# The output projections and MLPs of a two-layer decoder step as seven half-size block products in place of eight

## The chip, the cores and the metric

One core of a Trainium2 chip runs the whole program: one inference step of a two-layer decoder for a prompt of 1024 tokens and 8 sample tokens, all in fp32 inputs and outputs. The metric is device time in microseconds, the median of three runs.

## The reference, cut to what matters

The change touches the second half of each layer: the mixer's output projection, the residual, a norm and a squared-ReLU MLP.

```python
def sq_relu_mlp(x, w_up, w_down):
    h = jax.nn.relu(x @ w_up)
    return (h * h) @ w_down
...
        hp = hp + yp            # yp ends in "@ w_out", 1024 x 1024
        hp = hp + sq_relu_mlp(rms_norm(hp, norm_mlp[layer]), w_up[layer], w_down[layer])
```

The model width is 1024 and the MLP's 4096; the same is done for the sample tokens, which the kernel carries as 8 more columns beside the prompt's 1024.

## The kernel before, in words

Activations lie with features on the 128 partitions and tokens along the row: a tensor of width 1024 is 8 tiles (k = 0 to 7) of 128 x 1032. A matrix product is made exact enough by splitting each operand into a rounded part (hi) and a rest (lo), both of the type fp32r, and adding three products: hi x hi, hi x lo, lo x hi. TensorE (PE) runs them.

The unit of work is 128 output features: 8 k-tiles x 3 terms x 3 column chunks of 344, 72 matmuls (`unit_matmuls`, with `product_parts` at line 546). Units alternate between two slots of weight buffers and PSUM banks. For each unit SyncE (SP) loads 512 KB of weights (`load_unit`), GpSimd (POOL) splits them into hi and lo by eight 128x256 instructions (`split`, lines 535 and 538), and VectorE (DVE) evacuates the three banks. A unit's weights are split while the unit before it runs.

A layer's second half is two joined stages. `phase_out` makes hi and lo of the mixer's output (line 2155 on ScalarE (ACT), line 2165 on DVE), runs 8 units of the projection and adds each to the residual (`add_unit`, line 2190); behind each added tile ACT and DVE make the tile times the norm's gain as hi and lo (lines 574 and 580) and sum the squares (lines 588 and 596). `phase_mlp` takes the 4096 hidden features in four groups of 8 tiles. Eight up units are rectified and scaled out of PSUM by DVE (line 2303), squared and rounded by ACT (2275, 2277), and DVE subtracts the rounded part (2294); eight down units then add into the residual. So a layer has 8 + 64 units. The mean of squares is a small product with ones (line 641), then a reciprocal on DVE (626) and a square root on ACT (613). Loops over units are hardware loops. In a joined stage each engine goes from one part to the next without a barrier; every engine works its own queue in the written order, and what an instruction waits for holds up all behind it.

Layer 0's MLP is joined to the next projection (`phase_in1`), whose first unit uses the same slots; layer 1's is joined to `phase_final`, which turns the residual by PE transposes (line 2384) and stores it. The stages ahead of `phase_out` already load and split its first weight units.

Of the kernel before, what the change touches and what calls it, by code (L numbers as in the profile page):

```python
# [28 lines left out]
P = 128  # L29
D = 1024  # L30
# [98 lines left out]
class Machine:  # L129


    def __init__(self, ctx, nc, ins, outs):
# [127 lines left out]
        self.page_in = [signal(f"page_in{b}") for b in range(B)]  # L260

# [66 lines left out]
def place_in(m, layer):  # L328
# [27 lines left out]
    m.sq = [m.keys[:, 0, N * i:N * i + N] for i in range(2)]  # L356
# [40 lines left out]


def place_mlp(m):

    m.h_hi, m.h_lo = m.x_hi, m.x_lo
    m.x_hi, m.x_lo = m.next_hi, m.next_lo
# [148 lines left out]
def unit_matmuls(pe, m, slot, j, x_hi, x_lo, ready=None):  # L551
# [4 lines left out]
    for k in range(KT):  # L556
        if ready:
            ready(k)
        last = product_parts(m.nc, banks, m.w_hi[:, slot, k, :], m.w_lo[:, slot, k, :], x_hi[:, k], x_lo[:, k],
                             k == 0, k == KT - 1)  # L560
# [23 lines left out]
def square_tile(act, m, k, before=0):  # L584

    if k >= 3:
        act.wait_ge(m.sq_used.sem, m.sq_used.at(before * (KT - 1) + k - 2))
    m.nc.scalar.activation(m.sq[k % 2] if k else m.inv_rms[:], m.resid[:, k, :], ACT.Square).then_inc(m.sq_done.sem, 1)  # L588


def add_square(dve, m, k, before=0):

    dve.wait_ge(m.sq_done.sem, m.sq_done.at(before * KT + k + 1))
    if k:
        dve.drain()  # L595
        m.nc.vector.tensor_tensor(m.inv_rms[:], m.inv_rms[:], m.sq[k % 2], ALU.add).then_inc(m.sq_used.sem, 1)


# [6 lines left out]


def last_tile_act(act, m, gain):

    act.wait_ge(m.set_free.sem, m.set_free.at(2))
    scaled_tile(act, m, m.x_hi, gain, KT - 1)  # L610
    square_tile(act, m, KT - 1)
    act.wait_ge(m.mean_set.sem, m.mean_set.at(1))
    m.nc.scalar.activation(m.inv_rms[:], m.inv_rms[:], ACT.Sqrt).then_inc(m.inv_done.sem, 1)


def last_tile_dve(dve, m, gain):

    low_tile(dve, m, m.x_hi, m.x_lo, gain, KT - 1)
    add_square(dve, m, KT - 1)
    for c in range(CHUNKS):  # L620
        dve.wait_ge(m.ssq_done.sem, m.ssq_done.at(c + 1))
        ins = m.nc.vector.tensor_scalar(m.inv_rms[:, token_cols(c)], m.ps[6 + c % 2][:, 0:CH], 1.0 / D, EPS, ALU.mult, ALU.add)
        if c == 0:
            ins.then_inc(m.mean_part.sem, 1)
    dve.drain()
    m.nc.vector.reciprocal(m.inv_rms[:], m.inv_rms[:]).then_inc(m.mean_set.sem, 1)
    dve.wait_ge(m.inv_done.sem, m.inv_done.at(1))


def first_units(pe, m):  # L630
# [14 lines left out]
    unit_matmuls(pe, m, 0, 0, m.x_hi, m.x_lo, ready=ready)  # L645
# [10 lines left out]


def tile_final(eng, m, u):

    eng.wait_ge(m.set_free.sem, m.set_free.at(u + 3))  # L660
# [146 lines left out]
def phase_in0(m):  # L807
# [40 lines left out]
    with m.block() as block:  # L848

        @block.gpsimd  # L850
        def _(pool):
# [14 lines left out]
            for u in range(1, units + 1):  # L866
# [11 lines left out]
        def _(sp):  # L878
# [53 lines left out]
            for slot in range(2):  # L932
                load_unit(sp, m, slot, units // 2, w_out[:, :, slot * P:slot * P + P])
# [859 lines left out]
def phase_ml_chunks(m):  # L1793
# [16 lines left out]
    with m.block() as block:  # L1810
# [164 lines left out]
        def _(pool):  # L1975
# [26 lines left out]
            split_unit(pool, m, 1, 0)  # L2002
# [117 lines left out]
def phase_out(m, w_name, layer):  # L2120

    nc = m.nc
    w = m.ins[w_name].rearrange("(k p) n -> p k n", p=P)
# [1446 lines left out]
```

## Time and profile before

| | |
|---|---|
| runs, us | 2664.03, 2677.51, 2669.23; median 2669.23 |
| profiled execution: span, us | 2668.4 (first to last instruction) |
| profiled execution: its own time | not listed apart from the three runs; the median is 0.8 us over the span |
| instructions | 43114 |
| DMA, mean over the span | 71 GB/s |
| output projection and MLP, layer 0 | 443.36 to 1265.73 us of the span |
| the same, layer 1 | 1823.52 to 2645.36 us |

The profile names an instruction by line, engine, operation, and output <- inputs. PE is the matmul stream and PEld the weight loads that run beside it. Matmul records overlap, since each lasts until its drain: read a matmul's price from the distance of two starts, not from a record's length. A granted clock of 1.00 is 2.4 GHz.

### The profile page before, as it was taken

What the parts mean: (1) busy time and instruction counts of PE and PEld (TensorE: products, weight loads), DVE (VectorE), ACT (ScalarE), POOL (GpSimd) and SP (SyncE); (2) the same over time, 40 slices, a digit from 0 to 9 for tenths busy, and PEclk for the clock granted to TensorE, in tenths of its full rate; (3) what the DMA queues carried; (4) which work ended last, traced back from release to release, by engine and by line L of the source; (5) the groups of instructions that cost most, each with busy time, mean ns of one, the idle gap of its engine ahead of it and who ended that gap; (6) DMA issues with size and microseconds to landing.
All of it is one profiled execution on the core that took longest, in us unless ns stands there. A gap on an engine that the chain in (4) does not pass through costs nothing. (4 is left out here: it accounts for less than half of the span.)

```text
span 2668.4 us, 43114 instructions
## 1 busy us (share of the span) xinstructions
PE 2570.7 (96%) x16337; PEld 2452.9 (92%) x16337; DVE 1108.2 (42%) x2407; ACT 563.6 (21%) x1011; POOL 1201.0 (45%) x1526
## 2 busy tenths in 40 slices
PE   7999999999999999999898997999999999999998
PEld 7999978999999999999857985878999999999998
DVE  6968676342121121123359987653421121121223
ACT  3010253120010010111034554443120010110112
POOL 5444233655455565556402411002655465554552
PEclk9999999999999999999978997999999999999999
DMA  7535555111111111111302235102111111111111
GB/s 211 104 79 96 158 140 163 40 48 48 47 48 48 41 45 47 47 47 40 124 13 88 88 88 190 57 1 96 48 48 48 48 46 49 40 47 47 47 47 71
DMA packets 291412, 188.43 MB, mean 71 GB/s; under 512 B 41031, under 2 KB 281291, under 8 KB 290523
## 3 DMA queue, kind: packets, MB, share of 16 engines
q1 hardware_dynamic: 265642, 178.54, 22.1%
q10 hardware_dynamic: 25648, 8.32, 2.5%
q8 instruction: 71, 1.16, 0.2%
q14 instruction: 51, 0.41, 0.1%
HBM read 151.84 MB, written 34.98 MB: 70 GB/s over the span
## 5 line engine op out<-in xcount | busy, mean ns | idle before, releaser
L535 POOL TENSOR_TENSOR w_hi<-w_raw,ones 128x256 fp32r<-128x256 f32 x720 | 621.8, 895 | 1233.1 <-PE ps L546 1121.4
L538 POOL TENSOR_TENSOR w_lo<-w_raw,w_hi 128x256 fp32r<-128x256 f32 x720 | 535.3, 774 | 25.9 <-issue 0.5
L546 PE MATMUL ps<-out_x_hi,w_hi 128*128 128x344 f32 x1920 | 409.0, 321 | 6.9 <-DVE out_x_lo L2165 6.9
L546 PE MATMUL ps<-next_hi,w_hi 128*128 128x344 f32 x1920 | 413.2, 324 | 0.8 <-DVE proj L3097 0.8
L546 PE MATMUL ps<-next_lo,w_hi 128*128 128x344 f32 x1920 | 408.5, 321 | 0.0
L546 PE MATMUL ps<-out_x_lo,w_hi 128*128 128x344 f32 x1920 | 408.5, 321 | 0.0
L546 PE MATMUL ps<-next_hi,w_lo 128*128 128x344 f32 x1920 | 406.7, 320 | 0.0
L546 PE MATMUL ps<-out_x_hi,w_lo 128*128 128x344 f32 x1920 | 406.2, 320 | 0.0
L2190 DVE TENSOR_TENSOR resid<-ps,resid 128x344 f32 (+1 forms) x240 | 108.8, 508 | 706.0 <-PE ps L546 706.0
L546 PEld LDWEIGHTS ps<-out_x_hi,w_hi 128*128 128x128 f32 x1920 | 324.4, 189 | 7.2 <-issue 7.2
L546 PEld LDWEIGHTS ps<-out_x_lo,w_hi 128*128 128x128 f32 x1920 | 326.1, 190 | 0.0
L546 PEld LDWEIGHTS ps<-next_lo,w_hi 128*128 128x128 f32 x1920 | 326.0, 190 | 0.0
L546 PEld LDWEIGHTS ps<-next_hi,w_hi 128*128 128x128 f32 x1920 | 323.3, 189 | 2.1 <-issue 1.2
L546 PEld LDWEIGHTS ps<-next_hi,w_lo 128*128 128x128 f32 x1920 | 321.3, 188 | 0.0
L546 PEld LDWEIGHTS ps<-out_x_hi,w_lo 128*128 128x128 f32 x1920 | 320.7, 188 | 0.0
L2303 DVE SCALAR_TENSOR_TENSOR relu<-ps,inv_rms 128x344 f32<-128x344 f32 x192 | 87.1, 509 | 522.8 <-PE ps L546 520.5
L2275 ACT ACTIVATE relu<-relu 128x1032 f32<-128x1032 f32 x64 | 68.4, 1068 | 1099.8 <-DVE relu L2303 1099.8
L546 PE MATMUL ps<-in_x_hi,w_hi 128*128 128x344 f32 x480 | 114.9, 349 | 11.1 <-POOL w_lo L538 4.8
L546 PE MATMUL ps<-in_x_lo,w_hi 128*128 128x344 f32 x480 | 103.7, 325 | 0.0
L546 PE MATMUL ps<-in_x_hi,w_lo 128*128 128x344 f32 x480 | 103.5, 325 | 0.0
L546 PEld LDWEIGHTS ps<-in_x_hi,w_hi 128*128 128x128 f32 x480 | 82.5, 195 | 19.6 <-issue 14.5
L2294 DVE TENSOR_TENSOR out_x_lo<-relu,out_x_hi 128x1032 f32 (+1 forms) x64 | 90.0, 1406 | 19.3 <-issue 13.0
(561 smaller groups left out, 2645.2 us busy)
## 6 DMA issues: line engine op xcount, KB each, us to landing
w_raw<-in_w_up SPq DMA_DIRECT2D x64, 512.0 KB, 4.0
w_raw<-in_w_down SPq DMA_DIRECT2D x64, 512.0 KB, 3.7
w_raw<-in_w_in SPq DMA_DIRECT2D x36, 512.0 KB, 4.5
resid_spill<-resid SPq DMA_DIRECT2D x2, 4128.0 KB, 13.4
ml_inputs<-in_ring SPq DMA_DIRECT2D x16, 516.0 KB, 3.0
resid<-resid_spill SPq DMA_DIRECT2D x4, 2064.0 KB, 9.9
w_raw<-in_w_out SPq DMA_DIRECT2D x16, 512.0 KB, 4.1
keys<-in_cache_k SPq DMA_DIRECT2D x64, 128.0 KB, 2.0
```

Of the source, the lines that this page charges most:

```text
L535: m.nc.gpsimd.tensor_tensor(parts(hi[:, k]), x[:, k], one, ALU.mult)
L538: last = m.nc.gpsimd.tensor_tensor(parts(lo[:, k]), x[:, k], hi[:, k], ALU.subtract)
L546: ins = nc.tensor.matmul(out[c], parts(w), parts(x[:, token_cols(c)]), start=first and n == 0, stop=last and n == 2)
L2190: last = nc.vector.tensor_tensor(x, m.ps[3 * slot + c][:, 0:CH], x, ALU.add)
L2275: nc.scalar.activation(m.relu[slot], m.relu[slot], ACT.Square)
L2294: nc.vector.tensor_tensor(flat(parts(m.h_lo[:, bass.ds(u, 1), :])), m.relu[slot], flat(m.h_hi[:, bass.ds(u, 1), :]), ALU.subtract).then_in ...
L2303: last = nc.vector.scalar_tensor_tensor(m.relu[slot][:, token_cols(c)], m.ps[3 * slot + c][:, 0:CH], 0.0, m.inv_rms[:, token_cols(c)], ALU ...
```

## The change

`phase_out` and `phase_mlp` become one stage, written as nine stretches of one 1024 x 1024 x 1032 product each: stretch 0 is the output projection, stretches 1, 3, 5, 7 are the four groups' up products ("up") and 2, 4, 6, 8 their down products ("down"). Each product is cut in halves three ways: output tiles (i = 0, 1), k-tiles (j) and tokens (t), 516 columns to a half. Eight half-size block products would make it; Strassen's scheme makes it with seven, numbered as in the table `ORDER`. `W_TERMS` has the weight blocks (i, j) that a product's weight is the sum or difference of, `X_TERMS` the same for the operand blocks (j, t), and `C_TERMS` the output blocks (i, t) to which the result is added or from which it is subtracted. Five of the seven weights and five of the seven operands are sums.

A product has 4 steps, one for each of its output tiles, and a step is 4 k-tiles x 3 terms x 2 quarters of 258 columns: 24 matmuls into one of four PSUM bank pairs. A stretch is 28 steps, a layer 252; all loops are written out. Per step:

- POOL adds the two weight blocks (128x512) two steps ahead, and subtracts the rounded sum to make the lo part. Where the weight is a single block, POOL does nothing and DVE makes the lo part from the loaded tile.
- ACT rounds the step's weight (hi) three steps ahead.
- DVE adds the step's result into one or two blocks of 516 columns. In an up stretch the target is a hidden tile in SBUF, first filled by an ACT copy; the squared ReLU is then done from SBUF.
- The operand of a product is formed ahead, at the steps of `FORMED_AT`, by DVE (sum of blocks), ACT (hi) and DVE (lo). The norm's gain is applied while the first up's operands are formed. Those seven operands are also stored to DRAM, and the later ups load them back (2064 KB each, hi and lo) into four operand slots instead of forming them.
- Weights are loaded as tiles of 256 KB, each as soon as its last reader in the stretch before is done; all of a stretch's tiles have one place each.
- The sums of squares for the norm run in steps 20 to 32 of the layer, the reciprocal at step 38.

The stages ahead no longer split weights for the projection. The next stage reads its k-tiles in the order 0, 4, 1, 5, 2, 6, 3, 7, since the two halves of the output are finished together. The diff, cut to the core (steps of the queues; semaphores' totals, address helpers and the norm's ends are left out):

```diff
...
+ORDER = (2, 4, 1, 5, 7, 6, 3)
+W_TERMS = {2: ((1, 0), ALU.add, (1, 1)), 4: ((1, 1),), 1: ((0, 0), ALU.add, (1, 1)), 5: ((0, 0), ALU.add, (0, 1)),
+           7: ((0, 1), ALU.subtract, (1, 1)), 6: ((1, 0), ALU.subtract, (0, 0)), 3: ((0, 0),)}
+X_TERMS = {2: ((0, 0),), 4: ((1, 0), ALU.subtract, (0, 0)), 1: ((0, 0), ALU.add, (1, 1)), 5: ((1, 1),),
+           7: ((1, 0), ALU.add, (1, 1)), 6: ((0, 0), ALU.add, (0, 1)), 3: ((0, 1), ALU.subtract, (1, 1))}
+C_TERMS = {2: ((1, 0, ALU.add), (1, 1, ALU.subtract)), 4: ((0, 0, ALU.add), (1, 0, ALU.add)),
+           1: ((0, 0, ALU.add), (1, 1, ALU.add)), 5: ((0, 0, ALU.subtract), (0, 1, ALU.add)), 7: ((0, 0, ALU.add),),
+           6: ((1, 1, ALU.add),), 3: ((0, 1, ALU.add), (1, 1, ALU.add))}
+FIRST_TERMS = {2: ((1, 0), (1, 1)), 4: ((0, 0),), 5: ((0, 1),)}
+PARTS_OF = 4 * len(ORDER)
+STRETCHES = 1 + 2 * FF_GROUPS
+STEPS = STRETCHES * PARTS_OF
+HALF = N // 2
+QTR = N // 4
+HK = KT // 2
+FORMED_AT = (-8, -6, 2, 4, 8, 12, 16)
+FORMED_FIRST = (-3, -1, 2, 4, 8, 12, 16)
+FORMED_UP = (-8, -7, 2, 4, 8, 12, 16)
...
+def place_mlp(m):
+
+    m.left.close()
+    m.right.close()
+    m.ops = m.tile(m.left, "operands", [P, 4, 2, HK, HALF])
+    m.op_sum = m.tile(m.left, "operand_sums", [P, 2, HK, HALF])
+    m.w_tiles = m.tile(m.right, "weight_tiles", [P, KT, KT, P], side="right")
...
+    def formed_at(e):
+        pi = op_parts(e)[0]
+        at = (FORMED_FIRST, FORMED_UP)[pi] if pi < 2 else FORMED_AT
+        return pi * PARTS_OF + at[e % len(ORDER)]
...
+                if product == 7:
+                    sp.wait_ge(m.w_summed.sem, m.w_summed.at(sums_before(f) + 1))
+                    sp.wait_ge(m.w_lo_copied.sem, m.w_lo_copied.at(copies_before(f)))
+                    tile_in(pi + 1, 4 + q, 1)
+                    tile_in(pi + 1, q, 1)
...
+            for c in (6, 7):
+                for j in range(2):
+                    tile_in(0, c, j)
+            sp.dma_start(resid[:, HK:], m.spill[:, HK:]).then_inc(m.dma_a.sem, 16)
...
+                e = t // 4 + 3
+                if t > 0 and t % 4 == 0 and e in operands and is_loaded(e):
+                    slot, i = (e + 1) % 4, e % len(ORDER)
+                    of = first_x + i
+                    steps_done(sp, t)
...
+                    sp.dma_start(ops[:, slot], m.x_dram[:, i]).then_inc(m.x_in[slot].sem, 16)
...
+                nc.gpsimd.tensor_tensor(w_temp(f), x, y, op).then_inc(m.w_summed.sem, 1)
+
+            def low(f):
+                pool.wait_ge(m.w_hi_set.sem, m.w_hi_set.at(f + 1))
+                nc.gpsimd.tensor_tensor(parts(w_part(m.w_lo, f)), w_temp(f), w_part(m.w_hi, f), ALU.subtract
+                                        ).then_inc(m.w_lo_summed.sem, 1)
+
+            for f in range(-2, STEPS):
+                if f + 2 < STEPS and weight_sum(f + 2):
+                    add_tiles(f + 2)
+                if f >= 0 and weight_sum(f):
+                    low(f)
...
+                steps_done(pool, STEPS - 2)
+                pool.wait_ge(m.w_loaded0.sem, m.w_loaded0.at(32))
+                split(pool, m, m.raw[0], m.w_hi[:, 0], m.w_lo[:, 0]).then_inc(m.w_split.sem, 1)
...
+            def step(s):
+                e, r = s // 4, s % 4
+                if weight_sum(s):
+                    pe.wait_ge(m.w_lo_summed.sem, m.w_lo_summed.at(sums_before(s) + 1))
+                else:
+                    pe.wait_ge(m.w_lo_copied.sem, m.w_lo_copied.at(copies_before(s) + 1))
+                if s >= 4:
+                    if dve_adds(s - 4):
+                        added(pe, s - 4)
+                    if act_copies(s - 4):
+                        copied(pe, s - 4)
...
+                for k in range(HK):
+                    if r == 0 and k == 0 and is_loaded(e):
+                        slot = (e + 1) % 4
+                        pe.wait_ge(m.x_in[slot].sem, m.x_in[slot].at(16 * (loaded_no[slot].index(e) + 1)))
+                    if r == 0 and k % 2 == 0 and not is_loaded(e):
+                        pe.wait_ge(m.op_lo_set.sem, m.op_lo_set.at(2 * formed_no[e] + k // 2 + 1))
+                    for n, (w, x) in enumerate(((w_hi, x_hi), (w_hi, x_lo), (w_lo, x_hi))):
+                        for h in range(2):
+                            last = nc.tensor.matmul(m.ps_pair[r][:, h * 512:h * 512 + QTR], parts(w[:, k]),
+                                                    parts(x[:, k, h * QTR:(h + 1) * QTR]), start=k == 0 and n == 0,
+                                                    stop=k == HK - 1 and n == 2)
+                last.then_inc(m.step_done.sem, 1)
...
+            def weight_high(f):
+                term = W_TERMS[step_parts(f)[1]]
+                steps_done(act, f - 3)
+                if weight_sum(f):
+                    act.wait_ge(m.w_summed.sem, m.w_summed.at(sums_before(f) + 1))
+                    x = w_temp(f)
+                else:
+                    w_ready(act, f, term[0])
+                    x = w_block(f, term[0])
+                nc.scalar.copy(parts(w_part(m.w_hi, f)), x).then_inc(m.w_hi_set.sem, 1)
...
+                for half in range(2):
+                    k = slice(2 * half, 2 * half + 2)
+                    if is_sum(e):
+                        act.wait_ge(m.op_summed.sem, m.op_summed.at(2 * sum_no[e] + half + 1))
+                        last = nc.scalar.copy(parts(op_hi(e)[:, k]), op_temp(e)[:, k])
...
+            for t in range(-3, STEPS + 1):
+                if t > 0 and act_copies(t - 1):
+                    take(t - 1)
+                if t + 3 < STEPS:
+                    weight_high(t + 3)
...
+                for i, t, op in C_TERMS[product]:
+                    if (i, t) in first:
+                        continue
+                    to = by_quarters((hid if is_up(pi) else resid)[:, 4 * i + q, half_cols(t)])
+                    last = V.tensor_tensor(to, to, product_bank(s), op)
+                last.then_inc(m.added.sem, 1)
...
+            def add_blocks(e):
+                pi, product = op_parts(e)
+                (ja, ta), op, (jb, tb) = X_TERMS[product]
+                if pi:
+                    squared(dve, e)
+                for half in range(2):
+                    k = slice(2 * half, 2 * half + 2)
+                    V.tensor_tensor(op_temp(e)[:, k], block_of(hid, ja, ta)[:, k], block_of(hid, jb, tb)[:, k], op
+                                    ).then_inc(m.op_summed.sem, 1)
...
+                        x = op_temp(e) if is_sum(e) else block_of(hid, j, t)
+                        last = V.tensor_tensor(parts(op_lo(e)[:, k]), x[:, k], op_hi(e)[:, k], ALU.subtract)
+                    last.then_inc(m.op_lo_set.sem, 1)
...
+            for t in range(-3, STEPS + 2):
+                if 0 < t <= STEPS and dve_adds(t - 1):
+                    add(t - 1)
+                if 0 <= t + 2 < STEPS and not weight_sum(t + 2):
+                    weight_low(t + 2)
...
+                if t == PARTS_OF + 10:
+                    V.drain()
+                    V.reciprocal(inv_rms[:], inv_rms[:]).then_inc(m.stat_recip.sem, 1)
+                for e in in_slot(t, lambda e: 0, lambda e: is_sum(e) and not from_resid(e)):
+                    add_blocks(e)
+                for e in in_slot(t, lambda e: 1, lambda e: is_sum(e) and from_resid(e)):
+                    add_scaled(e)
+                for e in in_slot(t, lambda e: 3 if is_sum(e) and from_resid(e) else 2):
+                    low(e)
...
-          lambda m: joined(m, lambda m: phase_out(m, "w_out0", 0), lambda m: phase_mlp(m, 0), phase_in1),
+          lambda m: joined(m, lambda m: phase_mlp(m, "w_out0", 0), phase_in1),
...
```

## Rows read from the trace of the kernel before

**Rows 1.** The page: busy time by engine, and PE's granted clock in 40 slices.
```profile
PE 2570.7 (96%) x16337; PEld 2452.9 (92%) x16337; DVE 1108.2 (42%) x2407; ACT 563.6 (21%) x1011; POOL 1201.0 (45%) x1526
...
PEclk9999999999999999999978997999999999999999
```

**Rows 2.** Busy time by stretch: both stages, and a stretch without loops.
```profile
core 0: us, PE busy (x) PEld busy (x) DVE busy (x) ACT busy (x) POOL busy (x), PEclk, DMA share, GB/s
443.36:1265.73 822.37, 822.34 (x5191) 821.39 (x5191) 196.20 (x314) 107.39 (x102) 458.12 (x568) 1.00 0.17 51
1823.52:2645.36 821.84, 821.81 (x5190) 820.85 (x5191) 189.33 (x308) 107.41 (x102) 445.42 (x560) 1.00 0.16 50
...
1700.00:1800.00 100.00, 100.00 (x758) 80.04 (x757) 59.24 (x161) 44.81 (x107) 0.00 (x0) 1.00 0.03 8
```

**Rows 3.** The chain that ended last, layer 1's stage: start us, us, what.
```profile
1821.05 1.06 ACT out_x_hi L2155
...
1822.14 1.24 DVE out_x_lo L2165
...
1823.52 101.03 PE ps L546 x630
...
1926.58 718.96 PE ps L546 x4554
```

**Rows 4.** PE in order of time: wide, 128-column and one-column matmuls.
```profile
1802.73 1.88 PE L3309 MATMUL ps<-proj,hidden 128*128 128x512 f32 x4
1804.45 1.95 PE L3359 MATMUL ps<-keys,resid 128*128 128x128 f32 x16
1806.23 0.27 PE L3367 MATMUL ps<-ident,resid 128*128 128x128 f32 x1
...
2652.68 1.97 PE L2393 MATMUL ps<-ones,inv_rms 128*128 128x1 f32 x18
```

**Rows 5.** Groups of POOL instructions: xcount | busy us, mean ns | idle before.
```profile
L535 POOL TENSOR_TENSOR w_hi<-w_raw,ones 128x256 fp32r<-128x256 f32 x720 | 621.8, 895 | 1233.1 <-PE ps L546 1121.4 <-POOLq L2889 57.6 <-DMA w_raw<-in_w_out 32.6
L538 POOL TENSOR_TENSOR w_lo<-w_raw,w_hi 128x256 fp32r<-128x256 f32 x720 | 535.3, 774 | 25.9 <-issue 0.5
...
L1997 POOL TENSOR_TENSOR ml_work<-ml_work,resid 128x512 f32<-128x512 f32 x4 | 5.1, 1270 | 1.6 <-ACT ml_work L1959 1.6
```

**Rows 6.** POOL, then DVE, in order of time: start us, us.
```profile
1254.67 4.81 POOL L535 TENSOR_TENSOR w_hi<-w_raw,ones 128x256 fp32r<-128x256 f32 x4 [3.64 <-PE ps L546]
1259.63 2.83 POOL L538 TENSOR_TENSOR w_lo<-w_raw,w_hi 128x256 fp32r<-128x256 f32 x4
...
1279.44 2.82 POOL L535 TENSOR_TENSOR w_hi<-w_raw,ones 128x256 fp32r<-128x256 f32 x4
...
1254.56 1.36 DVE L2190 TENSOR_TENSOR resid<-ps,resid 128x344 f32<-128x344 f32 x3 [7.11 <-PE ps L546]
1255.84 1.35 DVE L580 SCALAR_TENSOR_TENSOR next_lo<-resid,vecs,next_hi 128x1032 fp32r<-128x1032 f32 x1
1257.29 1.60 DVE L596 TENSOR_TENSOR inv_rms<-inv_rms,relu 128x1032 f32<-128x1032 f32 x1
...
1277.07 6.60 DVE L626 RECIPROCAL inv_rms<-inv_rms 128x1032 f32<-128x1032 f32 x1
```

**Rows 7.** Groups of DVE instructions.
```profile
L2294 DVE TENSOR_TENSOR out_x_lo<-relu,out_x_hi 128x1032 f32 x48 | 67.7, 1410 | 14.0 <-issue 12.3
L2190 DVE TENSOR_TENSOR resid<-ps,resid 128x344 f32 x144 | 65.3, 508 | 459.0 <-PE ps L546 459.0
...
L596 DVE TENSOR_TENSOR inv_rms<-inv_rms,relu 128x1032 f32<-128x1032 f32 x26 | 41.0, 1575 | 3.1 <-issue 0.9
...
L2165 DVE TENSOR_TENSOR out_x_lo<-normed,out_x_hi 128x1032 fp32r<-128x1032 f32 x16 | 18.5, 1226 | 3.4 <-ACT out_x_hi L2155 3.4
...
L1375 DVE TENSOR_TENSOR resid<-ps,s_work 128x512 f32<-128x512 f32 x8 | 5.5, 690 | 0.5
```

**Rows 8.** Groups of ACT instructions.
```profile
L2734 ACT ACTIVATE resid<-ps 128x512 f32<-128x512 f32 x48 | 27.5, 604 | 28.4 <-PE ps L2683 28.1
...
L2155 ACT CAST out_x_hi<-normed 128x1032 fp32r<-128x1032 f32 x16 | 15.5, 1050 | 3.6 <-PEq L300 3.3 <-PEq L3277 0.3
```

**Rows 9.** DMA issues: xcount, KB each, median us from issue to landing.
```profile
w_raw<-in_w_up SPq DMA_DIRECT2D x64, 512.0 KB, 4.0
...
resid_spill<-resid SPq DMA_DIRECT2D x2, 4128.0 KB, 13.4
...
resid<-resid_spill SPq DMA_DIRECT2D x4, 2064.0 KB, 9.9
```

More of the change, by code:

```diff
@@ L865, in _ @@
                                     pattern=[[-1, P]], channel_multiplier=1).then_inc(m.pool_b.sem, 1)
[L866 removed]
+            for u in range(1, units):
                 if u == 2:
@@ new lines, in in_slot, with is_sum, from_resid, op_hi @@
+    def in_slot(t, lag, only=lambda e: True):
+        return [e for e in formed_ops if formed_at(e) + lag(e) == t and only(e)]
+    def is_sum(e):
+        return e in sum_no
+    def from_resid(e):
+        return op_parts(e)[0] == 1
+    def op_hi(e):
+        return ops[:, (e + 1) % 4, 0]
+    def op_lo(e):
+        return ops[:, (e + 1) % 4, 1]
+    def op_temp(e):
+        return op_sum[:, sum_no[e] % 2]
+    def block_of(x, j, t):
+        return x[:, HK * j:HK * j + HK, half_cols(t)]
+    def temp_no(n):
+        return {1: 2, 2: 1}.get(n, n % 4)
@@ new lines, in dve_adds, with act_copies, added @@
+    def dve_adds(s):
+        pi, product, q = step_parts(s)
+        return not (is_up(pi) and product == 2)
+    def act_copies(s):
+        pi, product, q = step_parts(s)
+        return is_up(pi) and product in FIRST_TERMS
+    added_by = [0] * (STEPS + 1)
+    copied_by = [0] * (STEPS + 1)
+    for s in range(STEPS):
+        added_by[s + 1] = added_by[s] + dve_adds(s)
+        copied_by[s + 1] = copied_by[s] + act_copies(s)
+    def added(eng, s):
+        eng.wait_ge(m.added.sem, m.added.at(added_by[s + 1]))
@@ L2152, in _ @@
+            for s in range(STEPS):
+                if s in (PARTS_OF + 8, PARTS_OF + 9):
+                    t = s - PARTS_OF - 8
+                    added(pe, s - 2)
+                    if act_copies(s - 2):
+                        copied(pe, s - 2)
+                    token_sum(t)
+                step(s)
+            for s in range(STEPS - 4, STEPS - 1):
+                added(pe, s)
         @block.scalar
         def _(act):
-            for k in range(KT):
-                nc.scalar.copy(parts(x_hi[:, k]), m.normed[:, k]).then_inc(m.tiles_ready.sem, 1)
@@ new lines, in add_scaled @@
+            def add_scaled(e):
+                pi, product = op_parts(e)
+                (j, t), op, second = X_TERMS[product]
+                dve.wait_ge(m.op_scaled.sem, m.op_scaled.at(scaled_no[e] + 1))
+                for k in range(HK):
+                    last = V.scalar_tensor_tensor(op_temp(e)[:, k], resid[:, HK * j + k, half_cols(t)],
+                                                  gain[:, HK * j + k:HK * j + k + 1], op_temp(e)[:, k], ALU.mult, op)
+                    if k % 2:
+                        last.then_inc(m.op_summed.sem, 1)
```

641 lines of the change are left out of this document (404 added, 237 removed).

## The prediction

> **What bounds the kernel now.** I read the page's busy line first: TensorE (PE) is busy for 96% of the span, at a granted clock of 9 tenths or more nearly throughout [rows 1]. Next, a table by stretches of the two stages that the change replaces: output projection and MLP take 822.37 us in layer 0 and 821.84 us in layer 1, PE is busy in all of it at full clock, and GpSimd (POOL) for 445 to 458 us, VectorE (DVE) for 189 to 196, ScalarE (ACT) for 107 [rows 2]. The chain of waits says the same: one piece of 4554 matmuls in 718.96 us, 157.9 ns each, with no wait [rows 3]. So in these stages (1644 of 2668 us) fewer PE nanoseconds are worth their full amount, as long as the other engines still keep ahead.
>
> **The matmuls.** Before: 72 units a layer (8 projection, 64 MLP) of 72 matmuls with 344 columns, 5184 x 157.9 ns = 818.4 us. After: 9 stretches x 7 products x 4 = 252 steps a layer, each 4 k-tiles x 3 terms x 2 column halves = 24 matmuls of 258 columns, so 6048. There are more matmuls, and the change pays if one takes under 818.4/6048 = 135.3 ns. No 258-column matmul of this kind stands in the trace; the nearest row is the 344-column one. If its time is proportional to columns: 118.4 ns. If what it takes over 344 columns at 2.4 GHz (157.9 - 143.3 = 14.6 ns) is fixed: 122.1 ns. From below, matmuls of one column start every 109 ns and of 128 columns every 111 (16 in 1.78 us), each with its own 128x128 weight load; 512 columns of plain fp32 take 430 ns [rows 4]. That floor is 112 ns. I take 120.3, between the two estimates from the nearest row: a step is 2.89 us, 252 steps 727.6 us. Gain: 90.8 us a layer, 181.6 us in all (160 at 122.1 ns, 282 at 112).
>
> The Trainium skill (TensorE: Matmul & The Clock Gate, Back-to-back issue gap) has N/2.4 + 2.5 ns for a warm matmul, which makes 145.8 for 344 columns where this trace has 157.9, so I go by the trace; by the rule 258 columns take 110 ns and the gain would be 307 us.
>
> **POOL.** It now adds two weight blocks and subtracts the rounded sum, two 128x512 instructions in each of the 20 steps of a stretch whose weight is a sum; the other 8 need none. One takes 1.27 us [rows 5], so 2.54 us against a step of 2.89: it fits, with 0.35 us to spare. ACT rounds the weights three steps ahead, so POOL has a lead of some 6 us (3 x 2.89 less 0.60 and 1.27) when the run of 16 such steps (products 1, 5, 7, 6) begins. But POOL is not independent of DVE. Four 128x256 POOL instructions take 2.83 us alone and 4.81 us when two DVE instructions that read two SBUF tiles run beside them: 1.0 us for each, about the DVE instruction's own time. The 6.60 us reciprocal, with one SBUF input, leaves them at 2.82 [rows 6]; and DVE's additions out of PSUM take their 508 ns beside POOL all the time [rows 7]. DVE pays too: a low part next to POOL takes 1410 ns on average, alone 1226 [rows 7]. The Trainium skill (SBUF — State Buffer, Who interferes with whom) states it as an exclusive lock between a DVE instruction with two SBUF inputs and a GpSimd one that reads SBUF; the trace agrees, and the rule speaks against this change, which doubles both kinds.
>
> **DVE, by stretch** (80.8 us of PE each). Prices: a 516-column addition out of PSUM 0.64 us (344 columns take 508 ns, three in a row 1.36 us, 512 columns 690 ns); two-input work on 1032 columns 1.23, on 512 or 516 0.69 to 0.72 [rows 6, 7].
> - down (MLP groups' second half): 48 additions 30.7, 8 weight low parts 5.5, 8 operand sums and 10 low parts 22.1: 58 us.
> - up, groups 1 to 3 (operands come back by DMA): 32 additions 20.5, weights 5.5, squared-ReLU 10.6, the next down's first operands 7.4: 44 us.
> - output projection: the 58 of a down, plus 8 additions of squares 5.5 and the first two operands of the up that follows 8: 72 us.
> - first up: additions 20.5, weights 5.5, ReLU 10.6, squares and means 7.3, reciprocal 6.6, five operands with their gain 23.8, the next down's 7.4: 82 us.
>
> To these come the waits for POOL. In the trace a two-input instruction gains 0.18 us (1410 against 1226) to 0.35 us (the added square, 1575 against 1226) on average; POOL's instruction is now 1.27/0.71 as long, so 0.3 to 0.6; I take 0.4. Output projection: 44 of them, 18 us, 90 against 81. First up: 62, 25 us, 107 against 81. Downs: 26, 10 us, 68 on average, but in their first 20 steps 50 + 10 against 58. Ups: nothing. PSUM has four buffers, so DVE may lag some 7 us before PE waits. What is queued behind a late DVE is its additions (PE needs the buffer four steps on), its operand sums (ACT's rounding stands in its queue for them, and the next weights' rounding behind that) and so POOL's low part. I take stalls of 5 us in the output projection, 18 in the first up and 2 in each of four downs, 31 a layer; from below 0 (alone, every stretch's DVE and POOL work is about PE's or less), from above the full excess: 9 + 26 + 4 x 10 = 75 a layer.
>
> **Start and end of the stage.** Now PE starts 2.5 us after ACT's first copy, behind one rounding and one low part [rows 3]. After the change POOL does three sums before its first low part, the third on tiles whose loads start only with the stage (512 KB land in 4.0 us [rows 9]): 4.3 + 2 x 1.27 = 6.9 us, and 1 to 2 us more beside DVE's first low parts. That is 6 us a layer (bounds 2 and 10). Going on to the next projection in layer 0, POOL must split its first unit, 2 x 2.83 us, from two steps (5.8 us) before the end, beside 16 two-input DVE instructions of the last norm: 5 us (0 to 10). At the very end half of the norm is done earlier: -1 us (-3 to +2).
>
> **What costs nothing.** ACT's roundings (1.05 us for 1032 columns, 0.60 for 512 [rows 8]) and copies come to at most 68 us in a stretch, the first up, in PE's shadow and nearly all in order with it; if that cover goes, weights come late as above. DMA: in an up of groups 1 to 3, seven operand loads of 2064 KB and 4 MB of weights in 81 us are 230 GB/s; the trace reads 2064 KB in 9.9 us with another such load beside it and writes 4128 KB in 13.4 us, 315 GB/s [rows 9]; a load has three products (35 us) of lead. If it were late, up to 10 us each. The loops are written out; PE holds 758 matmuls in 100 us, 100% busy, in a stage without loops [rows 2], and the new rate is 830, so I price instruction supply at 0 (up to 0.1 us a step, 50 us in all, if it falls short). The POOL splits taken out of the stages ahead lay in idle time.
>
> **Sum.** -181.6 + 2 x (31 + 6) + 5 - 1 = -104 us. The profiled execution has a span of 2668.4 us, 0.8 below the median of 2669.23, so no correction is needed beyond that: 2668.4 - 104 + 0.8 = 2566 us (-3.9%).
>
> **Rivals.**
> - *PE alone sets the pace*: buffers and lead swallow the stalls. For it: no engine's own work is much over PE's per stretch. Against: first up, 82 us before any wait. Stalls of 2 x 8 us leave 2668.4 - 166 = 2503 us.
> - *The matmul falls to the weight-load floor* of 112 ns: 282 - 78 gained, 2465 us. For it: smaller matmuls do run there [rows 4]. Against: 344 columns already take 14.6 ns over their columns. (The Trainium skill's rule for a warm matmul, above, asks for nearly this.)
> - *The queues couple harder*: every two-input DVE instruction waits for a whole POOL instruction, 75 to 80 us of stalls a layer: 2668.4 - 182 + 2 x 84 = 2655 us.
> - *The lock decides (slower)*: POOL cannot use its 8 free steps, since its lead is three steps, and all of DVE's two-input time (35 + 42 + 4 x 23 + 3 x 18 = 223 us a layer) falls between its instructions in the 180 sum steps: 180 x 2.5 + 223 + 72 x 2.89 = 881 us a layer against 818: 2795 us. It decides from an average step of 822/252 = 3.26 us, or 0.9 us of DVE in every sum step. Against: in ups much of that work lies in the free steps. For: nearly all other DVE time is additions that cannot be moved.
> - *The product saves nothing*: a 258-column matmul costs what one of 344 does: 6048 x 157.9 = 955 us a layer, 2942 us. Rows 4 speak against a flat price above 112 ns.
>
> **How the numbers follow.** Forecast, 2515 to 2620: 0.46. PE alone 0.16; floor 0.06; coupled queues, up to 2655: 0.10; around no change 0.07; slower 0.15, nearly all of it the lock. Within 0.5% (13 us) no change can be told from the spread of the runs shown. Faster 0.78, same 0.07, slower 0.15. The range takes in the forecast, PE alone, most of the coupled case and no change: 2480 to 2672; the forecast's own is 2515 to 2620.
>
> **What would show it.** Matmuls of 258 columns starting every 118 to 122 ns; POOL sums near 1.27 us, but 1.8 to 2.3 beside two-input DVE work; PE idle some 20 us in the first up, behind DVE or ACT, a few us in the output projection and downs, none in later ups; first matmul 8 to 9 us after the stage's start. I am wrong if matmuls are outside 112 to 123 ns, if PE waits throughout for POOL's low parts, or if the first up shows no more idle time than the others.

## The result, and the profile after

The changed kernel takes 2638.43 us (median of 4 runs, 2637.47 to 2646.31) against 2673.37 for the kernel before on the same chip: a ratio of 0.9885, 95% interval 0.9858 to 0.9912. Timed again it was 0.9904 (0.9878 to 0.9930). So it is faster, by 26 to 31 us as these ratios have it (the medians lie 35 and 27 us apart); the forecast was 104.

The page after (busy time by engine), against [rows 1]:

```profile
PE 2429.6 (92%) x18069; PEld 2296.6 (87%) x18069; DVE 1980.3 (75%) x3141; ACT 1028.1 (39%) x1843; POOL 1459.9 (55%) x1094
```

Busy time by stretch, columns as in [rows 2]: the whole stage of layer 0, then in it the output projection, the first up, the second up and the second down, then the stage of layer 1:

```profile
450.07:1248.71 798.64, 753.38 (x6056) 743.82 (x6056) 626.32 (x674) 334.40 (x508) 582.80 (x356) 0.98 0.38 126
450.07:545.30 95.23, 86.78 (x673) 84.51 (x674) 80.81 (x91) 40.05 (x58) 76.76 (x43) 0.97 0.44 144
545.30:656.20 110.90, 90.50 (x682) 88.15 (x682) 99.84 (x94) 60.10 (x95) 66.53 (x40) 0.92 0.42 144
744.80:825.90 81.10, 81.10 (x675) 81.10 (x674) 49.56 (x55) 34.32 (x58) 56.35 (x40) 1.00 0.47 157
825.90:912.40 86.50, 83.29 (x675) 81.43 (x674) 68.12 (x78) 29.94 (x41) 70.48 (x41) 1.00 0.37 123
...
1814.24:2612.33 798.09, 753.71 (x6056) 743.52 (x6056) 617.43 (x668) 335.65 (x510) 582.93 (x356) 0.98 0.37 125
```

The second up is the measure: PE never stops, and 28 steps take 81.10 us, 2.896 each. Nine such stretches are 730 us; a stage takes 798.1 to 798.6, so 68 to 69 us of it are stalls. They lie in the projection (14), the first up (30) and the downs (5.4 to 7.6 each); the three later ups have none. In layer 1 the split is the same (13, 31, 5.4 to 7.2). About 2 of the first up's 30 us are no stall: eight matmuls that sum over the features for the norm run there (1.5 us for the first four, 0.7 for the others).

What PE waited for in layer 0's stage (total us, times, longest; "issue" is time in which it waited for nothing that the profile shows):

```profile
PE ps L2438 <- POOL w_lo L2390: 24.4, 30, 9.3
PE ps L2438 <- DVE w_lo L2590: 13.8, 9, 3.0
PE ps L2412 <- DVE normed L2585: 8.6, 1, 8.6
PE ps L2438 <- DVE normed L2585: 4.7, 4, 2.2
PE ps L2438 <- issue: 3.0, 2, 2.0
```

The 9.3 is the wait before the first matmul; the other 45 us are inside, 29 of them for low parts of weights. That is not all of the 69: PE is also busy for 753.4 us where nine stretches without a stall are 730. In this stage 24.7 us of its work fall where the granted clock is 0.50, and there a matmul of 258 columns starts every 0.214 us in place of 0.121, so some 11 us (an estimate: 24.7 x (1 - 0.121/0.214)) are the lower clock's. In the changed kernel without the exclusion (x2, below) only 4.5 us of the same stage lie there.

The groups of POOL and DVE instructions (xcount | busy us, mean ns | idle before):

```profile
L2386 POOL TENSOR_TENSOR w_raw<-weight_tiles 128x512 f32<-128x512 f32 x356 | 596.9, 1685 | 13.4 <-DMA weight_tiles<-in_w_out 13.4
L2390 POOL TENSOR_TENSOR w_lo<-w_raw,w_hi 128x512 fp32r<-128x512 f32 x360 | 596.5, 1660 | 381.7 <-ACT w_hi L2481 381.7
...
L2585 DVE TENSOR_TENSOR resid<-resid,ps 128x516 f32<-128x516 f32 x480 | 308.2, 682 | 137.5 <-PE ps L2438 137.5
L2626 DVE TENSOR_TENSOR operands<-operand_sums,operands 128x1032 fp32r<-128x1032 f32 x120 | 212.6, 1811 | 0.0
...
L2600 DVE TENSOR_TENSOR operand_sums<-normed 128x1032 f32<-128x1032 f32 x100 | 156.2, 1601 | 1.3 <-PEq L3660 1.0 <-PEq L325 0.3
L2590 DVE TENSOR_TENSOR w_lo<-weight_tiles,w_hi 128x512 fp32r<-128x512 f32 x144 | 129.6, 900 | 39.8 <-ACT w_hi L2481 39.8
```

Each POOL instruction, 1270 ns alone [rows 5], now takes 1660 to 1685. DVE's low parts of 1032 columns, 1226 alone [rows 7], take 1811; its additions out of PSUM do not notice (682 ns here, 685 in x2).

The kernel's time went so (us, profiled executions; minus is gained):

| term | forecast | measured |
|---|---|---|
| matmuls, both layers | -181.6 | -184.4 (stages of 822.4 and 821.8 against 2 x 729.9 without stalls) |
| stalls, both layers | +62 | +137.2 |
| start of the stage, both | +12 | +11.0 |
| layer 0 on to the next projection | +5 | +9.6 |
| end | -1 | -0.4 |
| rest of the kernel (the remainder) | 0 | -6.2 |
| sum | -104 | -33.2 |

The last line but one is mostly not the change's. A stretch between the layers that neither kernel alters runs at whatever clock is granted; it is shown here for the kernel before, the changed one, and the changed one in its second profile:

```profile
1339.00:1411.00 72.00, 69.99 (x260) 38.19 (x261) 45.46 (x66) 33.85 (x76) 2.02 (x5) 0.79 0.05 12
```

```profile
1331.00:1397.00 66.00, 64.40 (x261) 35.58 (x261) 46.07 (x66) 34.25 (x77) 2.03 (x5) 0.87 0.06 13
```

```profile
1328.00:1407.00 79.00, 77.40 (x261) 41.75 (x260) 45.91 (x65) 34.51 (x77) 2.04 (x5) 0.72 0.05 11
```

The same work takes 66, 72 or 79 us. Below, therefore, single runs are compared by the length of their stages (798.6 and 798.1 us; 797.3 and 799.0 in the second profile) rather than by their total.

### The profile page after: what moved, and what is told of

Its sections match the earlier page's. It is cut to its first block and busy times, and to the rows that moved or that the text cites. A ratio compares the mean times of both kernels' runs of the same rounds, so it can differ in the third digit from the quotient of the medians.

```text
span 2635.2 us, 47436 instructions
## 1 busy us (share of the span) xinstructions
PE 2429.6 (92%) x18069; PEld 2296.6 (87%) x18069; DVE 1980.3 (75%) x3141; ACT 1028.1 (39%) x1843; POOL 1459.9 (55%) x1094
## 5 line engine op out<-in xcount | busy, mean ns | idle before, releaser
L2438 PE MATMUL ps<-operands,w_hi 128*128 128x258 f32 x8064 | 1324.3, 287 | 91.8 <-POOL w_lo L2390 48.8
L2438 PEld LDWEIGHTS ps<-operands,w_hi 128*128 128x128 f32 x8064 | 1127.6, 192 | 111.0 <-POOL w_lo L2390 62.2
L2438 PE MATMUL ps<-operands,w_lo 128*128 128x258 f32 x4032 | 820.3, 285 | 0.0
L2390 POOL TENSOR_TENSOR w_lo<-w_raw,w_hi 128x512 fp32r<-128x512 f32 x360 | 596.5, 1660 | 381.7 <-ACT w_hi L2481 381.7
L2438 PEld LDWEIGHTS ps<-operands,w_lo 128*128 128x128 f32 x4032 | 633.8, 192 | 0.0
L2386 POOL TENSOR_TENSOR w_raw<-weight_tiles 128x512 f32<-128x512 f32 x356 | 596.9, 1685 | 13.4 <-DMA weight_tiles<-in_w_out 13.4
L2481 ACT CAST w_hi<-w_raw 128x512 fp32r<-128x512 f32 x360 | 222.7, 620 | 536.7 <-PE ps L2438 328.0
L2585 DVE TENSOR_TENSOR resid<-resid,ps 128x516 f32<-128x516 f32 x480 | 308.2, 682 | 137.5 <-PE ps L2438 137.5
L541 POOL TENSOR_TENSOR w_hi<-w_raw,ones 128x256 fp32r<-128x256 f32 x144 | 117.4, 846 | 272.3 <-PE ps L552 231.1
L2626 DVE TENSOR_TENSOR operands<-operand_sums,operands 128x1032 fp32r<-128x1032 f32 x120 | 212.6, 1811 | 0.0
L544 POOL TENSOR_TENSOR w_lo<-w_raw,w_hi 128x256 fp32r<-128x256 f32 x144 | 117.5, 847 | 5.5 <-issue 0.5
```

The source lines that it names most:

```text
L544: last = m.nc.gpsimd.tensor_tensor(parts(lo[:, k]), x[:, k], hi[:, k], ALU.subtract)
L2386: nc.gpsimd.tensor_tensor(w_temp(f), x, y, op).then_inc(m.w_summed.sem, 1)
L2390: nc.gpsimd.tensor_tensor(parts(w_part(m.w_lo, f)), w_temp(f), w_part(m.w_hi, f), ALU.subtract).then_inc(m.w_lo_summed.sem, 1)
L2438: last = nc.tensor.matmul(m.ps_pair[r][:, h * 512:h * 512 + QTR], parts(w[:, k]), parts(x[:, k, h * QTR:(h + 1) * QTR]), start=k == 0 and ...
L2481: nc.scalar.copy(parts(w_part(m.w_hi, f)), x).then_inc(m.w_hi_set.sem, 1)
L2585: last = V.tensor_tensor(to, to, product_bank(s), op)
```

## The experiments

The theory: POOL and DVE exclude each other instruction by instruction, and both pay. The rivals: DVE's queue is too full whatever POOL does; or POOL has too little lead for 2.5 us a step, whatever DVE does.

**x1: POOL writes only.**

```diff
-nc.gpsimd.tensor_tensor(w_temp(f), x, y, op).then_inc(m.w_summed.sem, 1)
+fill(w_temp(f)).then_inc(m.w_summed.sem, 1)        # 8 memsets of 128x64
-nc.gpsimd.tensor_tensor(parts(w_part(m.w_lo, f)), w_temp(f), w_part(m.w_hi, f), ALU.subtract ...
+fill(w_part(m.w_lo, f)).then_inc(m.w_lo_summed.sem, 1)
```

> POOL's two instructions per summed weight become eight 128x64 memsets each: POOL writes the same amounts and is as busy as before (an estimate of 1.2 us for eight, from memsets of 530 ns for 512 and 205 ns for 128 columns), but reads no SBUF. The sums and their low parts are left out. Lock theory (a DVE instruction with two SBUF inputs and a POOL instruction that reads SBUF wait for each other's whole instruction): DVE's low parts of 1032 columns fall from 1811 to about 1230 ns, the stalls of 69 us a layer fall to 10 to 25 (start of the stage and the mean over the tokens stay), a stage takes 740 to 755 us, the run 2530 to 2555 us. Rival, DVE's own queue is too full whatever POOL does: stalls of 60 to 70 us stay, 2625 to 2640 us. Rival, POOL has too little lead for its 2.5 us a step: they stay as well, since POOL is as busy.

2529.64 us (before: 2671.65); stages 741.2 and 738.7. Its POOL and DVE groups, and its stage of layer 0:

```profile
L2372 POOL MEMSET w_lo<- 128x64 f32 x2880 | 272.7, 151 | 891.8 <-ACT w_hi L2486 891.7
...
L2631 DVE TENSOR_TENSOR operands<-operand_sums,operands 128x1032 fp32r<-128x1032 f32 x120 | 142.1, 1225 | 0.0
...
449.42:1190.66 741.24, 737.28 (x6055) 735.94 (x6056) 508.87 (x673) 334.07 (x508) 258.47 (x2848) 0.99 0.41 137
```

DVE's queue is the same, and 57 to 59 of the 69 us of stalls are gone: DVE is back at 1225 ns, so the rival of a full DVE queue falls. The other does not fall here. POOL was meant to be as busy, but the memsets overlap: 2880 of 151 ns make 272.7 us, 0.76 for eight where the sum or low part alone takes 1.27, so POOL's work is lighter as well; x5 has to decide. The Trainium skill (SBUF — State Buffer, Who interferes with whom) says that a DVE instruction with two SBUF inputs contends with a GpSimd instruction that reads SBUF, not with one that only writes it; this run agrees.

**x2: POOL's instructions on 128x32 columns.**

```diff
-nc.gpsimd.tensor_tensor(w_temp(f), x, y, op)
+nc.gpsimd.tensor_tensor(w_temp(f)[:, :, 0:8], x[:, :, 0:8], y[:, :, 0:8], op)      # low part likewise
```

> POOL's sums and their low parts work on 128x(4x8) columns; the rest of them is left out. All waits and orders stay. Lock theory: POOL's instructions are short, so DVE loses little to them: low parts of 1032 columns at 1230 to 1350 ns, stage 740 to 755 us, run 2530 to 2555 us. Rival, POOL has too little lead: the same gain, as POOL takes under 0.3 us an instruction. Rival, DVE's own queue is too full: about 2630 us, with the stalls of the first up (30 us) still there.

2511.93 us; stages 738.8 and 738.3. Layer 0's:

```profile
447.79:1186.55 738.76, 734.62 (x6056) 733.49 (x6056) 510.39 (x673) 333.87 (x508) 117.54 (x356) 1.00 0.41 137
```

No down stalls; the first up is 5.3 us longer than a down, 3.1 of them idle. The run and its stages are somewhat faster than the lock theory's ranges, and DVE's own queue is excluded a second time.

**x5: DVE's two-input work on 8 columns** (cut gives 8 columns from the second stretch on; operand sums and weight low parts likewise).

```diff
-V.tensor_tensor(parts(op_lo(e)[:, k]), x[:, k], op_hi(e)[:, k], ALU.subtract)
+V.tensor_tensor(parts(op_lo(e)[:, k, cut(pi, HALF)]), x[:, k, cut(pi, HALF)], op_hi(e)[:, k, cut(pi, HALF)], ALU.subtract)
...
```

> From the second stretch on, DVE's instructions with two SBUF inputs that form operands and weight low parts work on 8 columns; the rest of them is left out. POOL's work, DVE's additions out of PSUM, the squared ReLU and the sums of squares stay. Lock theory: the stalls behind the first stretch (55 us a layer) fall to under 15, POOL's sums return from 1685 to 1300 to 1400 ns, stage 745 to 760, run 2540 to 2565 us. Rival, DVE's own queue is too full: the same. Rival, POOL has too little lead: the waits for POOL's low parts in the downs (3 to 5 us each) stay, and the first up gains at most half of its 30 us: stage 775 or more, run over 2595 us. First stretch 95 us under all three.

2531.67 us; stages 745.4 and 746.8; downs 81.1, first up 89.4, first stretch 89 to 90, under the 95 expected of all three: the next stretch's first operands, formed during its last product, are light already. POOL's full load with its three steps of lead is harmless once DVE keeps off, so the second rival falls here. One piece of the first up shows the price of a single instruction (start us, us), first DVE's, then POOL's beside it:

```profile
561.15 4.87 DVE L2624 SCALAR_TENSOR_TENSOR operands<-resid,vecs,operands 128x8 fp32r<-128x8 f32 x4
562.28 1.26 POOL L2386 TENSOR_TENSOR w_raw<-weight_tiles 128x512 f32<-128x512 f32 x1
563.50 1.26 POOL L2390 TENSOR_TENSOR w_lo<-w_raw,w_hi 128x512 fp32r<-128x512 f32 x1
564.73 1.26 POOL L2386 TENSOR_TENSOR w_raw<-weight_tiles 128x512 f32<-128x512 f32 x1
```

Four DVE instructions of 8 columns take 4.87 us, 1.22 each: every one waits for one whole POOL instruction.

**x4: no sum over the tokens' features.**

```diff
-if s in (PARTS_OF + 8, PARTS_OF + 9):
-    added(pe, s - 2)
...
-    token_sum(t)
```

> The sum over the tokens' features on TensorE in the first up and the mean on DVE are left out (the statistics' reciprocal then works on partial sums). TensorE waits there 8.6 us in layer 0 for DVE's addition of two steps earlier, where all other waits for an addition reach four steps back. If that short reach is a cause of its own: first up 6 to 9 us shorter in each layer, run 2620 to 2627 us, other stretches as they are. If DVE is simply late there, the time comes back at the waits for low parts: under 3 us a layer, 2632 to 2638 us.

2624.14 us; stages 793.9 and 793.9 (-4.8, -4.1); first up:

```profile
544.15:649.70 105.55, 89.37 (x675) 87.47 (x674) 99.54 (x92) 59.98 (x95) 66.11 (x40) 0.94 0.44 151
```

The first up lost 5.3 and 6.5 us, at the edge of the expected 6 to 9; some of the 8.6 us wait comes back as others. About 2 us of the loss are the eight matmuls themselves, which this run leaves out too, so the short reach is worth 2 to 3 us a layer here. That it is a cause of its own x2 shows better: without the exclusion PE still waits there, 3.1 us in each layer:

```profile
PE ps L2412 <- DVE normed L2585: 6.2, 2, 3.1
```

**x3: POOL in halves.**

```diff
-nc.gpsimd.tensor_tensor(w_temp(f), x, y, op).then_inc(m.w_summed.sem, 1)
+for k in (slice(0, 2), slice(2, 4)):
+    last = nc.gpsimd.tensor_tensor(w_temp(f)[:, k], x[:, k], y[:, k], op)       # low part likewise
```

> Each POOL sum and low part is issued as two 128x256 instructions (0.71 us each where the kernel before ran them alone, 1.42 in place of 1.27 us). Lock theory with whole-instruction waits: what DVE waits for is half as long, low parts of 1032 columns fall from 1811 to 1500 to 1600 ns; where DVE is the late one TensorE gains (first up 111 to 103-107 us, projection 95 to 91-94), where POOL is (downs, 86.5) it loses 0 to 3 us each; run 2610 to 2640 us. Rival: the two engines share one port's time, and the size of a piece does not matter: DVE's durations stay at about 1800 ns and POOL's added 0.15 us an instruction is lost, run 2640 to 2665 us.

2655.95 us; stages 808.1 and 807.8. POOL's groups, and DVE's low parts:

```profile
L2393 POOL TENSOR_TENSOR w_lo<-w_raw,w_hi 128x256 fp32r<-128x256 f32 x720 | 689.9, 981 | 266.1 <-ACT w_hi L2485 266.1
L2387 POOL TENSOR_TENSOR w_raw<-weight_tiles 128x256 f32<-128x256 f32 x712 | 642.6, 926 | 10.9 <-issue 10.9
...
L2630 DVE TENSOR_TENSOR operands<-operand_sums,operands 128x1032 fp32r<-128x1032 f32 x120 | 191.3, 1632 | 1.1 <-ACT operands L2513 0.2
```

The first up fell to 105.1 and 107.2 us and DVE's low parts to 1632 ns, near what the theory asked (1500 to 1600) and not what the rival did (1800). But the downs rose to 90 and 91, where it had allowed a loss of 3 us, the projection rose to 97 to 98.5, where it had asked for a gain, and the run lies in the rival's range. **x7** turns the same screw from the other side:

```diff
-for half in range(2):
-    V.tensor_tensor(op_temp(e)[:, k], block_of(hid, ja, ta)[:, k], ...).then_inc(m.op_summed.sem, 1)
+V.tensor_tensor(op_temp(e), block_of(hid, ja, ta), ...).then_inc(m.op_summed.sem, 2)       # low part likewise
```

> DVE's operand sums and low parts of two 1032-column instructions become one of 2064 columns (those with the gain, in the first up, stay as they are). If each DVE instruction pays once for POOL, however long it is, the pair falls from 2 x 1811 = 3.6 us to 2.45 us plus one wait of 0.4 to 0.8: 2.9 to 3.3 us; the projection (95 us) gains 2 to 5 us, a down (86.5) 0 to 4, as POOL is held less often but longer; run 2620 to 2636 us. If what DVE pays grows with its columns (the engines share the time of one port): 3.5 to 3.7 us for 2064 columns, and a longer chain to the rounding: run 2636 to 2650 us.

2640.17 us; stages 794.4 and 794.1.

```profile
L2618 DVE TENSOR_TENSOR operands<-operand_sums,operands 128x2064 fp32r<-128x2064 f32 x60 | 174.6, 2910 | 7.2 <-ACT operands L2509 7.1
```

Low parts of 2064 columns take 2910 ns against 2 x 1811: one wait in place of two, as the theory asked. But the run lies in the rival's range, the projection gains at most 1.2 us where 2 to 5 were expected, and the downs stay at 86.2 to 87.2. Why, the same eight steps (products 5 and 7 of the second down) show, in the changed kernel, in x3 and in x7:

```profile
861.26:889.21 27.95, 25.23 (x193) 23.57 (x193) 22.97 (x23) 8.73 (x12) 27.95 (x17) 1.00 0.55 171
```

```profile
859.65:889.97 30.32, 24.83 (x193) 23.59 (x194) 21.30 (x22) 8.80 (x12) 30.32 (x33) 1.00 0.50 160
```

```profile
860.82:889.01 28.19, 24.17 (x193) 23.34 (x193) 21.49 (x18) 8.72 (x12) 28.19 (x17) 1.00 0.53 170
```

Here POOL, not DVE, is busy without a gap, and so sets the 3.49 us of a step. Its 16 instructions alone are 16 x 1.27 = 20.3 us: it pays 7.6. In halves they are 32 x 0.71 = 22.7: it pays 7.6 again. With merged DVE instructions it pays 7.9. DVE's eight instructions are 8 x 1.225 = 9.8 us alone. So where POOL is late it loses most of DVE's two-input time, however either is cut; where DVE is late, it gains from shorter POOL pieces.

**x6 and x9: is it lead?**

```diff
-FORMED_AT = (-8, -6, 2, 4, 8, 12, 16)
+FORMED_AT = (-8, -6, 1, 2, 5, 8, 12)       # x6
-steps_done(act, f - 3)
+steps_done(act, f - 2)                     # x9, with weight_high(t + 2) in place of t + 3
```

> Order alone: in downs the operands of products 1, 5, 7, 6, 3 are formed at steps 1, 2, 5, 8, 12 in place of 2, 4, 8, 12, 16. If a down's stall (5.5 to 7.5 us each) is too little lead for DVE's operand sums, three to four steps more of lead remove it: downs under 83 us, run 2618 to 2626 us. If it is the exclusion between DVE's two-input work and POOL's 16 consecutive sum steps, only one of the three operands moved leaves that run of steps: downs 84 to 88 us, run 2628 to 2642 us.

2663.53 us; stages 810.6 and 807.7; downs 89 to 91, worse than either expectation. More lead for the operands does not help.

> ACT rounds each weight block one step later: POOL's lead over TensorE is two steps in place of three; all work stays. In a down POOL's 20 x 2.54 us and DVE's two-input work of 27.6 us make 78 us, under TensorE's 81, so they would fit if POOL could use its 8 free steps; what stops it is the lead. If so, a step less of lead is lost in each run of 16 sum steps: downs 88 to 91 us in place of 86.5 to 88, run 2645 to 2670 us. If POOL and DVE exclude each other in all 28 steps alike and the lead is no matter, downs stay at 86 to 88 and the run at 2635 to 2648 us.

2689.29 us, slower than the kernel before (2671.00); stages 818.0 and 815.2; downs 88 to 92.6, most of them +3, and the first up 116.6, +5; the second down:

```profile
834.55:923.90 89.35, 83.79 (x675) 81.53 (x674) 72.25 (x80) 30.86 (x43) 70.38 (x41) 1.00 0.36 119
```

The run is beyond its range (the stages explain 37 of the 51 us over the changed kernel's median); nearly all downs are inside theirs. A step of POOL's lead is worth about 3 us a down. More than three steps were not tried.

**v1, v4, v5: the ends, and a better version** (v5 is v4 with x7's merged DVE instructions).

```diff
-sp.wait_ge(m.w_lo_copied.sem, m.w_lo_copied.at(copies_before(STEPS)))    # ahead of the next projection's weights: v1, v4, v5
-FORMED_FIRST = (-3, -1, 2, 4, 8, 12, 16)                                 # v1, with low(0) ahead of add_tiles(2)
+FORMED_FIRST = (-4, -1, 2, 4, 8, 12, 16)
+return (slice(0, 2), slice(2, 4)) if f // PARTS_OF == 1 else (slice(0, 4),)    # v4, v5: x3's halves in the first up alone
```

> Order alone, both ends of the stage: POOL forms the first low part before its third sum, DVE forms the projection's first operand one step earlier, and the next projection's weights (layer 0) are loaded without waiting for DVE's last weight low part. If these serial chains are the cost at the ends: first matmul 5.5 to 7 us after the stage's start in place of 9.4, and 3 to 6 us of idle TensorE in place of 9.4 on the way to the next projection; run 2620 to 2629 us, 1.6 to 2.0% under the kernel before. If POOL is only held up by DVE there, whatever the order: 2632 to 2638 us.

2635.09 us, 0.9878 (0.9849 to 0.9907). On the way to the next projection PE's idle time fell from 9.44 to 2.51 us; before the first matmul from 9.3 to 6.3. But in the projection PE then waited for the next operand, and of the start nothing was left (stages 802.3 and 801.4). Its waits from 436 to 560 us, and the first matmul after layer 0's stage:

```profile
PE ps L2439 <- DVE w_lo L2591: 8.9, 3, 4.2
PE ps L2439 <- DVE operands L2627: 6.3, 1, 6.3
...
1247.79 0.71 PE L552 MATMUL ps<-next_hi,w_hi 128*128 128x344 f32 x3 [2.51 <-DVE resid L2586]
```

> POOL's instructions in halves of 256 columns in the first up alone, where halves everywhere took 5.5 us off, and the next projection's weight load without its wait for DVE's last weight low part (2.9 us less between the layers in the run that had it): first up 104 to 108 us, all other stretches as in the changed kernel, run 2622 to 2629 us, 1.5 to 1.9% under the kernel before. If halves in one stretch delay the weights of the next, or the first up's gain came from something else: 2633 to 2640 us.

2623.08 us, 0.9816 (0.9789 to 0.9844); first up 106.6 to 107.6, stages 792.0 and 789.8.

> The halves in the first up and the earlier weight load (2623 us measured) with DVE's operand sums and low parts in one instruction each, which took 4 us off each stage alone (794.4 and 794.1 against 798.6 and 798.1). If the two gains add: stage 786 to 790 us, run 2613 to 2621 us. If the merged instructions hold up POOL's halves in the first up: stage 790 to 794, run 2620 to 2628 us.

2624.37 us, 0.9827 (0.9809 to 0.9844), beside the changed kernel on the same chip:

> The changed kernel itself, on the same chip as the best version: 2632 to 2645 us, 1.0 to 1.4% under the kernel before, stages of 798 us; every theory expects the same.

2645.42 us, 0.9904 (0.9878 to 0.9930). The intervals do not meet: v5 beats both kernels, by 21 us over the changed one. Its stage of layer 0 (layer 1: 786.2):

```profile
455.26:1243.29 788.03, 747.90 (x6055) 739.24 (x6056) 594.38 (x609) 333.75 (x508) 607.93 (x403) 0.99 0.38 127
```

The two gains add inside the stage, but the run misses the 2613 to 2621 us that went with that: the merged first operand starts PE 2 us later in each layer (11.0 and 11.1 us of idle time before the first matmul, 9.3 and 8.5 in v4). It is no faster than v4.

## Why the prediction was wrong

**Right:** the matmul (2.89 us a step forecast, 2.896 measured; the gain on PE alone 184 us against 181.6), the start (+5.5 against +6 a layer), no stalls in later ups, the first up as the worst place, DVE's PSUM additions free of POOL, no cost from DMA or instruction supply in the later ups. The direction held. The time lies in the wide range, 2480 to 2672, which took in nearly every rival, and outside the forecast's own 2515 to 2620.

**The step that failed** is the one that sized the lock: "In the trace a two-input instruction gains 0.18 us [...] I take 0.4", and from it "stalls of 5 us in the output projection, 18 in the first up and 2 in each of four downs, 31 a layer". Measured: 14, 30 and 5.4 to 7.6, 69 a layer. Three things stand in its place.

- *The lock was charged to DVE alone.* That half was near: DVE's low parts gained 0.59 us, its sums 0.38, its weight low parts 0.22. But POOL's instructions gained 0.39 to 0.42 as well, 40 of them a stretch, 16 us, against the 0.35 us a step that the prediction itself had found to spare. It named longer POOL sums (1.8 to 2.3 us) as something to see, and put no term for them in the sum. In the eight steps shown under x7 POOL then needs 3.49 us a step against PE's 2.90, and over a run of 16 sum steps three steps of lead do not cover that (x7, x9). This is the downs of layer 0 but the first, where 2.8 us of the waits are for DVE's low parts and 1.2 for POOL's; in its projection, inside the stage, 3.8 us are for POOL's and 4.7 for DVE's. ("Doubles both kinds" misread where the new work lies: by the prediction's own prices POOL's goes from 576 x 0.71 = 409 us a layer to 457, while DVE's two-input work, 56 instructions of 1.23 us or 69 us before, becomes 223.)
- *In the first up* each of DVE's 516-column instructions let one POOL instruction through. Start us and us, after:

```profile
566.30 4.55 DVE L2626 TENSOR_TENSOR operands<-operand_sums,operands 128x1032 fp32r<-128x1032 f32 x2
...
571.38 6.18 DVE L2621 SCALAR_TENSOR_TENSOR operands<-resid,vecs,operands 128x516 fp32r<-128x516 f32 x4
571.94 1.72 POOL L2390 TENSOR_TENSOR w_lo<-w_raw,w_hi 128x512 fp32r<-128x512 f32 x1
573.62 1.71 POOL L2386 TENSOR_TENSOR w_raw<-weight_tiles 128x512 f32<-128x512 f32 x1
...
578.21 2.09 PE L2412 MATMUL ps<-inv_rms,ones 128*128 128x258 f32 x4 [8.64 <-DVE normed L2585]
580.96 0.63 PE L2438 MATMUL ps<-operands,w_lo 128*128 128x258 f32 x2
...
583.36 0.40 PE L2438 MATMUL ps<-operands,w_lo 128*128 128x258 f32 x2
```

  Two low parts take 4.55 us in place of 2.45 and four with the gain 6.18 in place of 3.0 (748 ns each in x1), and PE stands for 8.64 us. The squared ReLU's 516-column instructions went from 697 ns (x1) to 1419. An average taken where POOL was half idle hid this: the prediction itself had read 1.0 us paid where the two really met [rows 6], and that was the price to use wherever both queues are full.
- *A wait not seen.* PE's sum over the features needs DVE's addition of two steps before, where the prediction counted on four PSUM buffers everywhere (3.1 us a layer without the exclusion, x2). And a stall slows what follows it: two matmuls after the 8.64 us take 0.63 us, two of the same kind 2.4 us later 0.40. In the first up the granted clock is 0.92 on average, so part of it ran at the lower of its two levels (1.2 and 2.4 GHz), and PE is busy for 90.5 us where x2, at 1.00, needs 83.24: 7 us of that stretch's 30, about 5 of them by the lower clock (11.8 us of PE's work lie there; the same estimate as above). The prediction had no term for this.

On to the next projection, +9.6 in place of +5: the weights' load waits on SP for DVE's last weight low part, a wait that the prediction had not followed; without it the idle time is 2.5 us (v1). Behind it the first matmuls run at the lower clock (344 columns start every 0.29 us, in the kernel before every 0.16) and lose 1.9 us more, which the table has in the remainder.

Of the rivals, the coupled queues ("every two-input DVE instruction waits for a whole POOL instruction", 75 to 80 us of stalls a layer, 2655 us, chance 0.10) came nearest; x5 shows its mechanism as worded for short instructions, while those of 1032 columns paid 0.59 us on average, less than half of POOL's 1.27. The slower rival was right that POOL's lead of three steps limits it (x9), but charged it with all of DVE's two-input time. Without the lock the kernel would take 2512 to 2532 us (x1, x2, x5), which is near the rival of PE alone (2503). Without it a stage is 57 to 60 us shorter (x1 and x2, which lighten POOL's own work too) or 51 to 53 (x5, where POOL's work is whole and the first stretch keeps most of DVE's).

## What to carry to other kernels

Where a change fills two engines whose instructions exclude each other, charge the time of the meetings to both, in the stretch where both queues are full, and set it against the lead of the one that feeds TensorE; an average from a stretch where one of them idles is too low. Shorter instructions on one of them help only where the other one is late; on the late one they cost. And a fix at one end of a chain is worth what the next wait in it leaves: at the start of the stage that was nothing.

## What the hardware showed that was not expected

- The exclusion is not quite a sum. POOL's 1.27 us and DVE's 0.75 us in alternation start a pair every 1.68 us, not every 2.0. In the eight steps of the down a POOL instruction takes 1.28 us, or 2.28 where one of DVE's (1.23 alone) falls in: POOL paid 7.6 of DVE's 9.8 us.
- POOL instructions that only write SBUF (memsets) leave DVE's two-input instructions at their time alone: 1225 ns (x1).
- A POOL instruction of 256 columns took 926 to 981 ns beside DVE (x3), 0.71 us alone [rows 6].
